# A mixture-of-experts stage: down product in four column tiles, token sum in two row tiles, the first refill in halves, and another expert kept outside the ring

## The edit

The places of y are laid chunk by chunk: the down product is written in four column tiles of 32 (expert and chunk), so that the 64 rows of one chunk stand together; the token sum takes them in two row tiles of 64, with one spread matrix of 128 columns in place of 256, and the token numbers count within a chunk. The expert kept outside the ring is number 23 and not 63; the refill loops are cut around it, and the last round loads all four slots. The first refill of gate and up weights is split: the first half of an expert's gate and of its up is loaded once the first four of pair 0's eight contraction steps are done, the second half after the last. The two slots of a pair share a load semaphore.

```diff
+KEPT_ROUND = SHARED_DOWN * 2 + 1
+KEPT = KEPT_ROUND * 4 + 3
...
-    c[:, M_TOK:M_TOK + TC] = np.arange(P)[:, None] + P * np.arange(TC)[None, :] + 1
+    c[:, M_TOK:M_TOK + TC] = np.arange(P)[:, None] + np.zeros((1, TC)) + 1
...
-        spread = nc.alloc_sbuf_tensor_at("spread", [P, NPAIR * S], F32R, offset=at_tmp)\
+        spread = nc.alloc_sbuf_tensor_at("spread", [P, NPAIR * P], F32R, offset=at_tmp)\
...
         def expert_gate_up(sp, L, k, e):
-            load_gate_up(sp, slot[k], one(e_gate, L, e), one(e_up, L, e), sem[f"gu{k}_in{L}"])
+            load_gate_up(sp, slot[k], one(e_gate, L, e), one(e_up, L, e), sem[f"gu{k // 2}_in{L}"])
+
+        def expert_half(sp, L, k, e, half):
+            for i, w in enumerate((e_gate, e_up)):
+                at, n = i * KC * DE, KC // 2 * DE
+                sp.dma_start(slot[k][:, at + half * n:at + (half + 1) * n],
+                             w[L, e].rearrange("(p c) f -> p (c f)", c=KC)[:, half * n:(half + 1) * n])\
+                  .then_inc(sem[f"gu{k // 2}_in{L}"], 16)
 
         def expert_down(sp, L, k, e):
-            load_down(sp, slot[k], one(e_down, L, e), sem[f"dn{k}_in{L}"])
+            load_down(sp, slot[k], one(e_down, L, e), sem[f"dn{k // 2}_in{L}"])
 
         def load_expert...
             def refill(i, kept=None):
                 for j in range(NPAIR):
                     mine = [k for k in (2 * j, 2 * j + 1) if k != kept]
-                    sp.wait_ge(sem[f"gu_pe{L}"], (i * NPAIR + j + 1) * 2)
-                    for k in mine:
-                        expert_gate_up(sp, L, k, ((i + 1) * NSLOT + k) % NE)
+                    if isinstance(i, int) and i == 0 and j == 0:
+                        for half in range(2):
+                            sp.wait_ge(sem[f"gu_pe{L}"], 2 * half + 2)
+                            for k in mine:
+                                expert_half(sp, L, k, NSLOT + k, half)
+                    else:
+                        sp.wait_ge(sem[f"gu_pe{L}"], (i * NPAIR + j + 1) * 4)
+                        for k in mine:
+                            expert_gate_up(sp, L, k, ((i + 1) * NSLOT + k) % NE)
                     sp.wait_ge(sem[f"down_pe{L}"], (i * NPAIR + j + 1) * 2)
                     for k in mine:
                         expert_down(sp, L, k, ((i + 1) * NSLOT + k) % NE)
 
-            with sp.Fori(0, n_rounds - 2) as i:
+            refill(0)
+            with sp.Fori(1, KEPT_ROUND - 1) as i:
                 refill(i)
-            refill(n_rounds - 2, NSLOT - 1)
+            refill(KEPT_ROUND - 1, NSLOT - 1)
+            with sp.Fori(KEPT_ROUND, n_rounds - 1) as i:
+                refill(i)
             sp.wait_ge(sem[f"down_pe{L}"], n_rounds * 4 - 2)
...
-            load_gate_up(sp, keep, e_gate[L, NE - 1], e_up[L, NE - 1], sem["keep_gu_in"])
-            load_down(sp, keep, e_down[L, NE - 1], sem["keep_dn_in"])
+            load_gate_up(sp, keep, e_gate[L, KEPT], e_up[L, KEPT], sem["keep_gu_in"])
+            load_down(sp, keep, e_down[L, KEPT], sem["keep_dn_in"])
...
-            group(0, False)
+            group(0, False, False)
             eng.wait_ge(sem["groups_dve"], L + 1)
             n_groups = pass_groups(eng)
             with eng.Fori(1, SHARED_DOWN) as i:
-                group(i, False)
-            group(SHARED_DOWN, False)
+                group(i, False, False)
+            group(SHARED_DOWN, False, False)
             with eng.Fori(SHARED_DOWN + 1, n_groups - 1) as i:
-                group(i, False)
-            group(n_groups - 1, True)
+                group(i, False, True)
+            group(n_groups - 1, True, True)
...
+        def kept(i, j):
+
+            return isinstance(i, int) and i == SHARED_DOWN and j == GP - 1
+
+        def missing(i, j, beyond):
+
+            return int((beyond and j % NPAIR == 1) or kept(i, j))
+
+        def pe_gate_up(pe, L, i, j, beyond):
 
             p, turn = i * GP + j, i * (GP // NPAIR) + j // NPAIR
             stored = [slot[j % NPAIR * 2 + e] for e in range(2)]
-            for e in range(2):
-                if last and j == GP - 1 and e:
-                    stored[e] = keep
-                    pe.wait_ge(sem["keep_gu_in"], BOTH["keep_gu_in"] * (L + 1))
-                else:
-                    pe.wait_ge(sem[f"gu{j % NPAIR * 2 + e}_in{L}"], (turn + 1) * 32)
+            if kept(i, j):
+                stored[1] = keep
+                pe.wait_ge(sem["keep_gu_in"], BOTH["keep_gu_in"] * (L + 1))
+            halves = 64 if j % NPAIR == 0 and not (isinstance(turn, int) and turn == 0) else 0
+            pe.wait_ge(sem[f"gu{j % NPAIR}_in{L}"], (turn + 1) * 64 + halves - 32 * missing(i, j, beyond))
...
-                    if c == KC - 1:
+                    if c % 4 == 3:
                         mm.then_inc(sem[f"gu_pe{L}"], 1)
...
             stored = [slot[j % NPAIR * 2 + e] for e in range(2)]
-            for e in range(2):
-                if last and j == GP - 1 and e:
-                    stored[e] = keep
-                    pe.wait_ge(sem["keep_dn_in"], BOTH["keep_dn_in"] * (L + 1))
-                else:
-                    pe.wait_ge(sem[f"dn{j % NPAIR * 2 + e}_in{L}"], (turn + 1) * 16)
+            if kept(i, j):
+                stored[1] = keep
+                pe.wait_ge(sem["keep_dn_in"], BOTH["keep_dn_in"] * (L + 1))
+            pe.wait_ge(sem[f"dn{j % NPAIR}_in{L}"], (turn + 1) * 32 - 16 * missing(i, j, beyond))
...
             for half in range(2):
                 for c in range(2):
-                    for e in range(2):
-                        mm = pe.matmul(PS[0][CAP * e:CAP * e + CAP, half * 512:(half + 1) * 512], ht[:, c, CAP * e:CAP * e + CAP],
-                                       expert(stored[e])[1][:, c, half * 512:(half + 1) * 512], start=c == 0, stop=c == 1)
-                        if half and c:
-                            mm.then_inc(sem[f"down_pe{L}"], 1)
+                    for u in range(TC):
+                        for e in range(2):
+                            rows, places = CAP * u + WIN * e, CAP * e + WIN * u
+                            mm = pe.matmul(PS[0][rows:rows + WIN, half * 512:(half + 1) * 512], ht[:, c, places:places + WIN],
+                                           expert(stored[e])[1][:, c, half * 512:(half + 1) * 512], start=c == 0, stop=c == 1)
+                            if half and c and u == TC - 1:
+                                mm.then_inc(sem[f"down_pe{L}"], 1)
...
             for part in (yhi, ylo):
-                for q in range(4):
-                    tc, half, rows = q % TC, (q // TC + turn + j) % 2, slice(WIN * q, WIN * (q + 1))
-                    mm = pe.matmul(ACC[tc][:, half * 512:(half + 1) * 512], spread[rows, j, tc * P:(tc + 1) * P],
-                                   part[rows, half * 512:(half + 1) * 512],
-                                   start=isinstance(p, int) and p == 0 and turn == 0 and part is yhi, stop=last and turn == 1 and part is ylo)
-                    if last and turn and part is ylo and q >= 2:
+                for tc in range(TC):
+                    rows = slice(CAP * tc, CAP * (tc + 1))
+                    mm = pe.matmul(ACC[tc][:, turn * 512:(turn + 1) * 512], spread[rows, j, :],
+                                   part[rows, turn * 512:(turn + 1) * 512],
+                                   start=isinstance(p, int) and p == 0 and part is yhi, stop=last and part is ylo)
+                    if last and turn and part is ylo:
                         mm.then_inc(sem["acc_pe"], 1)
...
-                act.wait_ge(sem[f"gu_pe{L}"], (p + 1) * 2)
+                act.wait_ge(sem[f"gu_pe{L}"], (p + 1) * 4)
...
-                        V.tensor_copy(gslot[half, :, 1], got[half, :, e, 2])
+                        for u in range(TC):
+                            there, here = CAP * u + WIN * e, CAP * e + WIN * u
+                            V.tensor_copy(gslot[there:there + WIN, :, 1], got[here:here + WIN, :, e, 2])
...
-                    V.tensor_scalar(spread[:, j % 2, :], mcon[:, M_IOTA + 1:M_IOTA + 1 + S], gslot[:, j, 1:2], None,
```

More of the change, by code:

```diff
@@ L115 @@
 EACH = ["pick_dve", "slots_pe", "gates_dve", "gather_pe", "xhi_act", "xlo_dve", "xg_act", "xg_dve",
-        "gu_pe", "silu_act", "h_dve", "spread_dve", "ht_pe", "ht_act", "down_pe", "ya_act", "yd_dve", "half_pe", "comb_pe"] + [f"{part}{k}_in" for part in ("gu", "dn") for k in range(NSLOT)]
+        "gu_pe", "silu_act", "h_dve", "spread_dve", "ht_pe", "ht_act", "down_pe", "ya_act", "yd_dve", "half_pe", "comb_pe"] + [f"{part}{k}_in" for part in ("gu", "dn") for k in range(NPAIR)]
 SEMS = (
@@ L730, in pe_slots @@
             mm.then_inc(sem[f"slots_pe{L}"], 1)
-        def pe_gate_up(pe, L, i, j, last):
+        def kept(i, j):
[3 more added lines that the diff above has]
+        def pe_gate_up(pe, L, i, j, beyond):
             p, turn = i * GP + j, i * (GP // NPAIR) + j // NPAIR
             stored = [slot[j % NPAIR * 2 + e] for e in range(2)]
-            for e in range(2):
```

(19 more changed lines are left out.)

## The program it belongs to

```python
gate, eidx = ...            # top 6 of 64 experts for each token, weights scaled to 2.5
def body(acc, blk):
    tok, w, e = blk
    xb = xf[tok]
    h = jax.nn.silu(xb @ w_gate[e]) * (xb @ w_up[e])
    return acc.at[tok].add((h @ w_down[e]) * w[:, None]), None
shared = (jax.nn.silu(xf @ sh_gate) * (xf @ sh_up)) @ sh_down
return (routed + shared).reshape(B, S, D)
```

## Baseline

| | us |
|---|---|
| median of 3 runs (lowest to highest) | 1326.66 (1326.54 to 1328.49) |
| the profiled execution, its own time | 1328.11 |
| its span | 1326.3 |
| TensorE busy | 1206.6 (91%) |
| VectorE busy | 365.1 (28%) |
| ScalarE busy | 257.3 (19%) |
| HBM read | 442.63 MB, mean 335 GB/s over the span |

### Profiler output for the unedited kernel

One profiled execution on the slowest core, in us unless ns is written; L12 is line 12 of the kernel. 1 busy time (PEld: TensorE's weight loads), 2 busy tenths in 40 slices (PEclk: granted clock), 3 DMA queues, 4 the chain that ended last, 5 costly groups with the idle time before them and its releaser, 6 DMA issues.

```text
span 1326.3 us, 15983 instructions
## 1 busy us (share of the span) xinstructions
PE 1206.6 (91%) x6187; PEld 556.8 (42%) x6187; DVE 365.1 (28%) x741; ACT 257.3 (19%) x544; POOL 16.0 (1%) x22
## 2 busy tenths in 40 slices
PE   8989999999999998999878799999999998999984
PEld 4556453433434343434344654443434344343431
DVE  0575451212112121212142436321212121111214
ACT  1343221111111111112102632121111111111110
POOL 0000000000000000000010001000000000000000
PEclk9996999999999999999979899999999999999997
DMA  9345439999999999999863406599999999999991
GB/s 338 77 171 242 166 129 380 420 419 420 420 419 420 421 420 422 420 421 420 334 248 127 190 2 261 218 420 418 420 421 419 419 420 421 420 421 420 421 379 64
DMA packets 67728, 444.39 MB, mean 335 GB/s; under 512 B 7648, under 2 KB 12128, under 8 KB 16352
## 3 DMA queue, kind: packets, MB, share of 16 engines
q1 hardware_dynamic: 67680, 443.71, 82.1%
HBM read 442.63 MB, written 1.05 MB: 335 GB/s over the span
## 4 chain that ended last, share of the span: by engine, by line
PE 86%; DVE 5%; issue 5%; ACT 4%; POOL 1%; DMA 0%; POOLq 0%; DVEq 0%; SPq 0%
PE psum L755 34%; PE psum L780 17%; PE psum L714 5%; PE psum L874 4%; PE psum L619 4%; PE psum L806 4%; PE psum L790 2%; PE psum L554 2%; DVE room L1629 2%; PE psum L642 2%; PE psum L1015 2%; ACT room L1170 1%; PE psum L1041 1%; PE psum L727 1%; PE psum L595 1%
## 5 line engine op out<-in xcount | busy, mean ns | idle before, releaser
L755 PE MATMUL psum<-ring,arena 128*64 128x512 f32 x2016 | 460.5, 602 | 35.6 <-issue 35.6
L755 PEld LDWEIGHTS psum<-ring,arena 128*64 128x64 f32 x2016 | 165.1, 139 | 321.1 <-issue 320.8
L780 PE MATMUL psum<-ring,room 128*64 128x512 f32 x1008 | 233.8, 598 | 3.6 <-issue 1.7
L1638 DVE TENSOR_TENSOR y_low<-psum,y_high 128x1024 fp32r<-128x1024 f32 x64 | 78.4, 1225 | 367.4 <-ACT y_high L1163 367.4
L1629 DVE SCALAR_TENSOR_TENSOR room<-room,arena,psum 128x256 f32<-128x256 f32 x64 | 30.7, 480 | 375.9 <-ACT room L1170 375.9
L780 PEld LDWEIGHTS psum<-ring,room 128*64 128x64 f32 x1008 | 73.4, 136 | 132.6 <-issue 118.7
L1163 ACT CAST y_high<-psum 128x1024 fp32r<-128x1024 f32 x64 | 64.8, 1012 | 253.3 <-PE psum L780 253.3
L1170 ACT ACTIVATE room<-psum 128x256 f32<-128x256 f32 x64 | 24.6, 385 | 424.3 <-PE psum L755 424.3
L806 PE MATMUL psum<-y_high,spread 32*128 32x512 f32 x512 | 64.9, 496 | 5.0 <-issue 4.9
L714 PE MATMUL psum<-onehot,x_high 128*128 128x256 f32 x256 | 65.7, 297 | 0.0
L714 PE MATMUL psum<-onehot,x_low 128*128 128x256 f32 x256 | 63.0, 283 | 0.0
(11 more groups left out here) (232 smaller groups left out, 901.9 us busy)
## 6 DMA issues: line engine op xcount, KB each, us to landing
ring<-in_expert_w_gate SPq DMA_DIRECT2D x126, 1024.0 KB, 14.4
ring<-in_expert_w_up SPq DMA_DIRECT2D x126, 1024.0 KB, 17.1
ring<-in_expert_w_down SPq DMA_DIRECT2D x126, 1024.0 KB, 17.0
ring<-in_swa_nsa_w_in SPq DMA_DIRECT2D x8, 1036.0 KB, 14.1
room<-in_swa_nsa_w_out SPq DMA_DIRECT2D x1, 4096.0 KB, 14.2
room<-in_mla_w_out SPq DMA_DIRECT2D x1, 4096.0 KB, 20.7
ring<-in_mla_w_in SPq DMA_DIRECT2D x1, 2688.0 KB, 10.9
ring<-in_mla_w_uq SPq DMA_DIRECT2D x1, 2304.0 KB, 8.8
```

Of the source, the lines that this page charges most:

```text
L755: mm = pe.matmul(BANK[2][CAP * e:CAP * e + CAP, :], xg[:, c, 2 * j + e, :], expert(stored[e])[0][:, c], start=c == 0, stop=c == KC - 1)
L780: mm = pe.matmul(PS[0][CAP * e:CAP * e + CAP, half * 512:(half + 1) * 512], ht[:, c, CAP * e:CAP * e + CAP], expert(stored[e])[1][:, c, ha ...
L1638: V.tensor_tensor(ylo, PS[0][:, :], yhi.bitcast(F32), ALU.subtract).then_inc(sem[f"yd_dve{L}"], 1)
```

## Forecast, written ahead of the run

The prediction took weight loads to bound each mixture stage. Pair 31 starting 10.4 us earlier, less about 1.5 us, was put at about 9 to 10 us per layer, giving 1307 us, range 1299 to 1316 us.

## On the chip

Run time stayed within half a per cent, down by 0.34%.

The changed kernel takes 1321.66 us (median of 8 runs, 1319.05 to 1323.71) against 1326.61 us (8 runs); the ratio is 0.9966, 95% interval 0.9952 to 0.998. The time lies above the forecast range. The profiled execution has a span of 1319.1 us against 1326.3 us.

A forecast was written before the change was run, and what follows sets the result against it.

The forecast's parts named there:

- the loads pace the stage: Mixture stages: weight loading sets the pace, 59.8 us of loading against TensorE's 55.3 us for four pairs.
- the first refill in halves: Stage start: halving the first gate and up refill starts the load stream 3.5 us earlier, half of 7.04 us.
- 10.4 us earlier: Stage end: TensorE starts pair 31 at 638.9 us instead of 649.3 us, since expert 63 travels last.
- a queue that is short now and then: Deduction of about 1.5 us: queue short before pair 1 releases its slots, and backlog drained at skipped expert 23.
- most of the backlog: Mid-stage: leaving out expert 23 drains most of the backlog just before a gather; shares the 1.5 us deduction.
- keep the streaming time: Down product: streaming time stays, 16 records in 3.65 us, if four tiles of 32 overlap as two of 64 do.
- The few tenths expected of the token sum: Token sum: should gain a few tenths of a microsecond, hidden until the last pair.
- The strongest way to be slower: Down product: column tiles overlap at most two at a time; pair 16.3 us, total about 1490 us; chance of slower 0.06.

## Looking back

### Why the prediction was wrong

The forecast was 1307 us in a range of 1299 to 1316, by three steps: the loads pace the stage; the first refill in halves starts their stream 3.5 us earlier; and with expert 23 instead of 63 kept outside the ring the last pair, pair 31, no longer waits behind pair 30, so that it starts 10.4 us earlier, less 1.5 us for a queue that is short now and then. (10.4 less 1.5 is 8.9 us for each stage, which gives 1308.8 us; the forecast put it at 9 to 10 us.) Measured were 1321.66 us against 1326.61 us. The first step held except beside the skipped expert; the other two were mis-sized, the 1.5 us for the short queue most of all.

**The main cause: the queue of loads ran dry where expert 23 is skipped.** Expert 23 is now loaded ahead of the stage, so 3.146 MB, or 7.5 us of loading, are missing in the middle of the stream, in the refill for pair 11. The forecast said that this drains "most of the backlog" (the loads issued and not yet landed) and took 1.5 us off for it and for the short queue at the start. In fact the changed kernel's DMA rate is 385 GB/s in the 60 us around the skip, where it was 420 before; that is 5.1 us of loading lost, and 5.9 us in the second stage. A byte that is saved in a stream is time saved only if the engine that gives the slots back keeps the queue filled. Here the shared expert's down product, 7.1 us of TensorE, stands in pair 10, right ahead of the skip; pair 11 is the next one, and the gather of the next group stands in it. The forecast did not count this product, though the number of the kept expert is worked out from its place. Two runs show that it is the cause. Moved three groups later, into a stretch with a full queue, the same kernel takes 1315.0 us instead of 1321.7, and the rate at the skip is 419. Left out, it takes 1308.4 us, while the kernel before does not react to leaving it out (1325.1 us, ratio 0.9999, 0.998 to 1.0017). With expert 63 kept again and the rest of the change in place the time is 1320.0 us: as it stands, the move of the kept expert earned nothing. Leaving the product out earns 6.6 us more than moving it; the hole, which is gone in both, does not explain that part.

**The halved first refill earned less.** Its first load is issued at 195.78 us, 3.7 us after pair 0's start and not 7.4, as forecast. But the forecast counted this lead in full, apart from the 1.5 us shared with the skip. The early stretch is slow: 268 GB/s from 197 to 203 us, 315 GB/s in the 5 us from 200 us, and the full rate only from 205 us on. The queue is not empty there, as the DMA engines are busy for 0.97 and 0.99 of the time. It is the transfers of the half loads that take longer; before, whole loads were at 421 GB/s from 203 to 206 us, 2.5 us after the first was issued. Why the halves are slow no run shows:

```profile
197.00:203.00 6.00, 4.35 (x33) 1.23 (x32) 1.35 (x4) 0.76 (x2) 0.00 (x0) 1.00 0.97 268
200.00:205.00 5.00, 4.20 (x36) 1.34 (x38) 1.05 (x4) 0.43 (x2) 0.00 (x0) 1.00 0.99 315
205.00:210.00 5.00, 5.00 (x26) 1.60 (x24) 1.23 (x1) 0.95 (x1) 0.00 (x0) 1.00 1.04 422
```

Between two kernels that differ in the halving alone (expert 63 kept in both) the medians are 1320.0 and 1322.8 us, 1.4 us for each stage. There the gain has a second bound: without the halving pair 30 waits 1.71 us for its weights; with it, it does not wait at all, as it starts at 633.20 us, right behind the down product of pair 29 (629.57 us and 3.64 us long).

**A cost that the forecast left out: the clock behind the last wait.** Before, pair 30 waited for its weights, its first product took 8.78 us, and pair 31 followed without a wait. Now pair 31 waits, 2.09 us in the first stage and 2.12 in the second, and takes the 8.78 us itself. The granted clock of the changed kernel, around its first product in the first stage, says why:

```profile
643.80:647.20 3.40, 3.38 (x10) 1.17 (x12) 0.28 (x1) 0.00 (x0) 0.00 (x0) 0.56 0.99 407
```

The mean over these 3.4 us is 0.56 of full speed, near the lower of the two levels, 1.2 GHz, after a wait of 2.09 us. The forecast let pair 31 start earlier but kept its length, as if it still came straight after pair 30; in this execution the clock loss belongs on its side of the sum, once for each stage (8.78 - 7.09 = 1.7 us). It does not come with every wait: with the old tilings put back, pair 31 of the first stage waits 2.11 us and takes 7.09 us. Farther ahead in the stage the loads absorb such a loss: in the kernel before, a first product of 8.72 us (at 455.32 us) and one of 7.09 us (at 515.17 us) are followed by the next pair 14.96 and 14.95 us after their start, behind waits of 0.38 and 2.02 us.

The Trainium skill, "TensorE: Matmul & The Clock Gate", section "What's actually happening", describes TensorE's default as throttled and activity as what releases it; the trace agrees in the direction, with 0.56 behind the wait of 2.09 us and 1.00 from 260 to 440 us, where the longest wait ahead of a first product is 1.27 us.

Put together for the first stage, in the profiled executions: pair 31 starts 456.2 us after pair 0 in the kernel before, 451.8 us in the changed one and 448.5 us with the shared product moved. So of the 10.4 us forecast for this start, the hole at the skip takes 3.3 (less than the 5.1 us of loading that are lost there) and the halved refill brings 1.4 in place of 3.5, which takes 2.1. That leaves 5.0 us; measured are 4.4 us, so 0.6 us is not accounted for. The clock then takes 1.7 us of this gain in the length of pair 31's first product, whose down product starts at 654.72 us against 658.41 us, 3.7 us earlier than before, or 2.6 us relative to the stage. Twice 2.6 us is about the 5 us measured.

**The tilings.** The forecast that four column tiles of 32 keep the streaming time was right: 3.64 us against 3.65 us for the down product of one pair. The Trainium skill, "TensorEngine Tiling (Array Packing)", section "Theoretical Speedup", gives up to 4x for a small dimension of 32; the trace agrees, as twice as many records of half the width take the same time (32 records in 3.64 us, 16 in 3.65 us). The few tenths expected of the token sum did not come: two products of 64 rows take 0.50 us where four of 32 rows took 0.51. An ordinary pair even became longer, 12.83 us from one first product to the next against 12.70 us. The strongest way to be slower, tiles that do not overlap, did not happen.

**What stays open.** The tilings with the shared semaphores, alone, are 4.3 us faster than the kernel before (1322.8 against 1327.1 us, ratio 0.9973, 0.9957 to 0.9988), and make no difference when the halved refill and the moved expert are there too (1321.7 us with and without the tilings). The profiled executions show pair 30 without the slow clock in the one and with it in the other, 1.7 us in each of two stages, which has the right size. The tilings need not be what took it away: the kernel before without the shared product, old tilings in place, was profiled at 1322.92 us, also with 7.09 us for pair 30 in both stages, behind waits of 2.19 and 2.09 us. The kernel before itself scatters from 1318.3 to 1328.1 us, with most of its times near 1327 us and some near 1323 us. Two slow first products are 3.4 us apart from none, so these could be executions with and without them; that is an estimate, as only one execution of each kernel was profiled, and no run varied the length of a wait alone. So this part of the cause was not settled.

### What to carry to other kernels

In a stage paced by loads, less to load helps only if the queue stays filled. Before you take a load out of the stream, compare the backlog at that place with what is taken away plus every extra piece of work that holds slots there. Here the backlog is some 10 us by an estimate: a gate matrix lands 13.8 us after its issue in the median, and 2.5 us of that are its own 1.05 MB at 421 GB/s. Taken away were 7.5 us of loads, and 7.1 us of work held the slots; the same skip with that work moved away was worth 6.6 us more. And when the last wait of a stage moves from one step to the next, the step behind it can start at the slow clock: allow for that in its length.

### What the runs showed of the hardware

Short waits cost clock now and then, not always, and the two lengths of the same product are sharp: 7.04 to 7.09 us or 8.72 to 8.79 us, nothing between in the long stretches read. In the first stage of the kernel before TensorE waits seven times for 2.0 to 2.2 us, and three of the seven products behind these waits are slow:

```profile
455.32 8.72 PE L755 MATMUL psum<-ring,arena 128*64 128x512 f32 x32 [2.19 <-issue]
470.28 7.09 PE L755 MATMUL psum<-ring,arena 128*64 128x512 f32 x32 [0.38 <-issue]
...
515.17 7.09 PE L755 MATMUL psum<-ring,arena 128*64 128x512 f32 x32 [2.06 <-issue]
...
530.12 8.79 PE L755 MATMUL psum<-ring,arena 128*64 128x512 f32 x32 [2.02 <-issue]
```

In the profiled execution of the kernel with the shared product moved, one wait of 2.33 us (at 626.20 us) is followed by a product of 7.09 us, and the next of 2.12 us (at 641.17 us) by one of 8.78 us. So the length of the wait alone does not decide it. One product takes 1.7 us more when it happens, which is a third of the whole gain measured here.

Loads in halves were slower than whole ones: 268 GB/s from 197 to 203 us of the changed kernel, with the DMA engines busy for 0.97 of the time, against 421 GB/s at 0.99 from 203 to 206 us of the kernel before.
